# Second passes of a two-pass stick-breaking attention: one exp per step, and every other full step in reverse order

## What was changed

Three things are changed in the second passes. From the second step of a batch on, ScalarE waits for the whole step and does one exp of 2048 columns (1024 in a half step), which raises `w_rdy` by 2 at once, where two of half the size raised it by 1 each. Steps of full width without a diagonal, from the third of a batch on, are marked `back` in turns. In a `back` step TensorE does `tri`, then `carry`, then `scores`, with the accumulation started by `tri`; the other steps stay `scores`, `carry`, `tri`.

```diff
+        for b, bt in enumerate(batches):
+            back = False
+            for i in range(bt["n"]):
+                stp = steps[bt["s0"] + i]
+                whole = not stp["half"] and stp["diag"] is None and i > 1
+                back = whole and not back
+                stp["back"] = back
...
             # scores
-                                       rhs=QT[...], start=(pq == 0), stop=True, skip_group_check=True)
+                                       rhs=QT[...],
+                                       start=(pq == 0 and not (w == "B" and stp["back"])), stop=True, skip_group_check=True)
...
             # tri
-                                   rhs=cols(LW[...], 1, stp["half"]), start=False, stop=True, skip_group_check=True)
+                                   rhs=cols(LW[...], 1, stp["half"]), start=stp["back"], stop=True, skip_group_check=True)
...
             # pe_prog, second pass
                     keys_here(s, "B")
+                    if steps[s]["back"]:
+                        e.wait_ge(w_rdy, 2 * (s - 2) + 1)
+                        tri(s, 0)
+                        e.wait_ge(w_rdy, 2 * (s - 2) + 2)
+                        tri(s, 1)
+                        carry(s)
+                        for x in range(2):
+                            scores(s, z, x, "B").then_inc(arg_rdy, 1)
+                        continue
...
             # act_prog, second pass
                     half = steps[s]["half"]
+                    if steps[s]["i"] > 0:
+
+                        e.wait_ge(arg_rdy, 2 * s + 2)
+                        e.activation(out=cols(LW[:, s % RS, :], 4, half), in_=cols(second_pass_banks(s), 4, half), func=AF.Exp).then_inc(w_rdy, 2)
+                        continue
                     for x in range(2):
                         e.wait_ge(arg_rdy, 2 * s + x + 1)
```

More of the change, by code:

```diff
@@ L1066, in scores @@
                         ins = e.matmul(z[:, c0 + lo:c0 + 256], lhsT=KT[rh * 64:(rh + 1) * 64, sl, pp * 512 + j * 128:pp * 512 + (j + 1) * 128],
-                                       rhs=QT[rh * 64:(rh + 1) * 64, qs, pp * 256 + lo:pp * 256 + 256], start=(pq == 0), stop=True, skip_group_check=True)
+                                       rhs=QT[rh * 64:(rh + 1) * 64, qs, pp * 256 + lo:pp * 256 + 256],
+                                       start=(pq == 0 and not (w == "B" and stp["back"])), stop=True, skip_group_check=True)
                 if stp["diag"] is not None:
@@ L1109, in tri @@
                     ins = e.matmul(cols(z[:, g * 512:(g + 1) * 512], 1, stp["half"]), lhsT=negTri,
-                                   rhs=cols(LW[:, s % RS, g * 512:(g + 1) * 512], 1, stp["half"]), start=False, stop=True, skip_group_check=True)
+                                   rhs=cols(LW[:, s % RS, g * 512:(g + 1) * 512], 1, stp["half"]), start=stp["back"], stop=True, skip_group_check=True)
                 return ins
```

## The computation

```python
z = einsum('bhqd,bhkd->bhqk', qb, k) * scale
log_1m = where(visible, log_sigmoid(-z), 0)          # -softplus(z)
later = cumsum(log_1m, reverse=True) - log_1m        # over the keys behind
w = where(visible, exp(log_sigmoid(z) + later), 0)
out = einsum('bhqk,bhkd->bhqd', w, v)
```

## Baseline

| | before |
|---|---|
| time, median of 3 (lowest) | 1830.52 us (1828.38) |
| profiled execution: its own time, and its span | 1827.65 us, 1826.1 us |
| spans of the 8 cores | 1806.9 to 1826.1 us |
| TensorE matmul busy (PE) | 1685.5 us, 92% |
| ScalarE busy (ACT) | 1398.9 us, 77% |
| VectorE (DVE), GpSimd (POOL) busy | 29%, 22% |
| ScalarE, softplus (L1396) | x592, 543.0 us, idle before 36.5 us |
| ScalarE, exp (L1403) | x592, 522.2 us, idle before 15.5 us |
| granted TensorE clock, mean of this core | 0.970 |

### Profiler output for the unedited kernel

How to read it: one execution, slowest core, us unless ns; L and a number is a source line. 1 busy time by engine, 2 the same in 40 slices (tenths; PEclk the granted TensorE clock), 3 DMA queues, 4 the chain that set the end, 5 groups by cost and what they waited for, 6 DMA issues and landing times.

```text
span 1826.1 us, 38799 instructions; the slowest of 8 cores (1806.9 to 1826.1 us)
## 1 busy us (share of the span) xinstructions
PE 1685.5 (92%) x14192; PEld 741.4 (41%) x14192; DVE 529.8 (29%) x790; ACT 1398.9 (77%) x1681; POOL 403.0 (22%) x557
## 2 busy tenths in 40 slices
PE   3899999999999789999999999999999999999996
PEld 1344444443444334334334344343333344444445
DVE  2356665654000010223214132133023131222212
ACT  2455656544333589999999999999999999999991
POOL 2223232223443120012112021021002031112232
PEclk9899999999999779999999999999999999999999
DMA  9745555324653283365568375576425475667794
GB/s 190 214 139 162 151 162 153 104 80 93 118 109 94 83 172 122 111 164 101 159 163 171 107 172 125 150 187 140 129 92 134 113 172 150 134 150 151 155 197 90
DMA packets 264629, 253.89 MB, mean 139 GB/s; under 512 B 132896, under 2 KB 223136, under 8 KB 264320
## 3 DMA queue, kind: packets, MB, share of 16 engines
q0 software_dynamic: 138800, 94.14, 28.7%
q1 hardware_dynamic: 124928, 156.98, 28.6%
q10 hardware_dynamic: 720, 0.29, 0.1%
HBM read 241.13 MB, written 42.21 MB: 155 GB/s over the span
## 4 chain that ended last, share of the span: by engine, by line
PE 29%; ACT 25%; issue 11%; DMA 0%; DVE 0%; ACTq 0%; POOLq 0%; DVEq 0%; SPq 0%
ACT b_LW L1403 18%; PE b_Z L1066 10%; PE b_Z L1140 6%; ACT b_LW L1396 6%; PE b_Z L1100 4%; PE b_Z L1151 3%; PE b_Z L1160 3%; PE b_Z L1109 1%; PE b_Z L1071 1%; DMA b_V<-v_d 0%; PE b_Z L1120 0%; ACT L1398 0%; ACT L1389 0%; DVE b_base L1335 0%; ACT b_warm L1389 0%
## 5 line engine op out<-in xcount | busy, mean ns | idle before, releaser
L1396 ACT ACTIVATE b_LW<-b_Z 128x1024 bf16<-128x1024 f32 (+1 forms) x592 | 543.0, 984 | 36.5 <-PE b_Z L1066 18.0
L1403 ACT ACTIVATE b_LW<-b_Z 128x1024 bf16<-128x1024 f32 (+1 forms) x592 | 522.2, 979 | 15.5 <-PE b_Z L1109 14.6
L1066 PE MATMUL b_Z<-b_QT,b_KT 64*128 64x256 bf16 (+1 forms) x4736 | 416.3, 273 | 72.4 <-ACT b_LW L1396 32.6
L1066 PEld LDWEIGHTS b_Z<-b_QT,b_KT 64*128 64x128 bf16 x4736 | 161.0, 95 | 362.6 <-issue 353.2
L1109 PE MATMUL b_Z<-b_LW,b_cb 128*128 128x512 bf16 (+1 forms) x1184 | 294.3, 371 | 0.0
L1326 DVE CAST b_CS<-b_Z 128x512 bf16<-128x512 f32 (+1 forms) x127 | 79.2, 624 | 458.2 <-PE b_Z L1100 458.2
L83 PE MATMUL ps<-xwo,wt 128*128 128x512 bf16 x896 | 197.9, 381 | 4.7 <-ACT fo L693 3.9
L1002 POOL TENSOR_TENSOR f_mg<-f_m 128x512 bf16<-128x512 f32 (+1 forms) x40 | 41.9, 1048 | 599.6 <-DVE f_m L1293 598.7
L1140 PE MATMUL b_Z<-b_LW,b_V 128*64 128x256 bf16 (+1 forms) x2368 | 161.4, 280 | 7.4 <-DMA b_V<-v_d 5.6
L1109 PEld LDWEIGHTS b_Z<-b_LW,b_cb 128*128 128x128 bf16 x1184 | 92.1, 98 | 126.9 <-issue 59.9
L1328 DVE TENSOR_TENSOR b_CS<-b_Z,b_base 128x512 bf16<-128x512 f32 x152 | 104.9, 690 | 130.5 <-PE b_Z L1100 130.5
(11 more groups left out here) (103 smaller groups left out, 1436.2 us busy)
## 6 DMA issues: line engine op xcount, KB each, us to landing
b_KT<-kt_d SPq DMA_DIRECT2D x138, 512.0 KB, 4.3
b_V<-v_d SPq DMA_DIRECT2D x69, 512.0 KB, 4.9
xs<-hT SPq DMA_DIRECT2D x15, 2048.0 KB, 10.8
f_wr<-w_br POOLq DMA_DIRECT2D x37, 256.0 KB, 6.9
v_d<-vo POOLq DMA_DIRECT2D x65, 128.0 KB, 2.6
kt_d<-kto POOLq DMA_DIRECT2D x64, 128.0 KB, 2.0
g_d<-fo POOLq DMA_DIRECT2D x64, 128.0 KB, 2.1
f_wr<-w_out POOLq DMA_DIRECT2D x32, 256.0 KB, 6.2
```

The costliest lines, as they stand in the source:

```text
L1066: ins = e.matmul(z[:, c0 + lo:c0 + 256], lhsT=KT[rh * 64:(rh + 1) * 64, sl, pp * 512 + j * 128:pp * 512 + (j + 1) * 128], rhs=QT[rh * 64:( ...
L1396: e.activation(out=cols(LW[:, s % RS, x * 1024:(x + 1) * 1024], 2, half), in_=cols(first_pass_bank(x), 2, half), func=AF.Softplus).then_in ...
L1403: e.activation(out=cols(LW[:, s % RS, x * 1024:(x + 1) * 1024], 2, half), in_=cols(second_pass_banks(s)[:, x * 1024:(x + 1) * 1024], 2, ha ...
```

## A guess before measuring

The prediction took the joined handover of two four-bank sets to bound second-pass steps, 2.01 us in place of 1.84. Full steps 42 us, half steps 4 and batch ends 7, together about 50, gave 1880 us, range 1852 to 1902.

## Timing with the edit

Change in run time: +2.8%.

The kernel with the change takes 1881.2 us (median of 3, lowest 1877.38) against 1830.52 before: a ratio of 1.0279, 95% interval [1.0249, 1.0309]. It is slower by 50.7 us. The ratio is over fast executions alone (one of the three on each side was slow, at 1869.7 and 1921.72 us), so it need not be the quotient of the two medians.

The account below looks back on a forecast made before the run.

Parts of the forecast that it names:

- joined handover: Second passes: four banks filled wholly, then emptied wholly, only two such sets; 2.01 us a step in place of 1.84.
- The cycle: One set of four banks, second passes: 1.91 TensorE + 0.08 + 1.89 exp + 0.14 = 4.02 us for two steps.
- The gain on ScalarE: Second passes: a fixed cost of about 162 ns per exp is removed; one exp of 2048 takes about 1.89 us.
- The gain on TensorE: The reversed order gains only at seams between steps, where TensorE would now stand waiting.
- The sum: Whole kernel: 42 us on full steps, about 4 on half steps, 7 on batch ends; together about 50 us.
- the half steps: Half steps of the second passes: they add about 4 us.
- the ends of 17 batches: Each batch ends with an exp of 1.89 in place of 1.03 us, some 0.4 stays; 7 us.
- The way to no slowdown: Second passes: TensorE's part about 1.7 us, exp 0.1 shorter, step 1.83; near 1835 us; chance of within 2% 0.27.

## Looking back

### Why the prediction was right

The main cause of the 50.7 us is the joined handover of PSUM between TensorE and ScalarE in the second passes. A step's four banks are now filled whole before exp starts and emptied whole before the next scores go in, and there are only two such sets in the eight banks. One set's cycle is then the sum of everything, 1.92 us of TensorE + 0.08 to hand over + 1.89 us of exp + 0.13 to hand back, by the trace 4.03 us from one exp to the next of the same set; that is the time of two steps, 2.015 each, against 1.84 before. With the same two waits joined in the kernel before, its two short exps and its order kept, it took 1889.6 us, ratio 1.0332 [1.0297, 1.0366]: the waits alone cost what the change costs, and a little more. The prediction named this mechanism and its size per step; that its time, 1880 us, came within 2 us of the measured one is in part luck, as the sum below shows.

- **The cycle.** Forecast 4.02 us for two steps, measured 4.03, in pair after pair. Each of its terms held: the long exp 1.89 us (from a line through 594 ns at 512 columns and 1026 at 1024; mean measured 1876 ns), the handovers 0.08 and 0.14 (measured 0.08 and 0.13), TensorE's step 1.91 (measured 1.92).
- **The gain on ScalarE.** One exp of 2048 columns in place of two of 1024 does save: the second exp of a pair ends 3.65 - 1.88 = 1.77 us after the first, two short ones take 2 x 0.92 = 1.84. But 0.07 us of throughput can't show where a dependency of 4.03 us per pair binds. The Trainium skill's page "Perfetto Trace Analysis", section "Optimizing Scalar/DVE Operations", says that grouping into larger operations can improve throughput if the engine is saturated, and that where ScalarE or VectorE is not saturated but causes bubbles on other engines, breaking up instructions may let work finish sooner. The traces agree with both: before the change ScalarE's exps stood 0.92 us apart without a gap, and the larger operation saved 0.07 us per step on it; after the change ScalarE stands idle for 0.38 us per pair of steps and TensorE for 0.37 us, and the kernel with the two shorter exps is the faster one.
- **The gain on TensorE.** The reversed order was forecast to bring its saving just where TensorE would stand waiting. With the long exp alone, all steps in forward order, the kernel took 1881.87 us, ratio 1.0295 [1.0267, 1.0322], the same as with both. With the reversed order alone and short exps it took 1831.97 us, ratio 1.0027 [1.0012, 1.0042]: there the two exps of a step, 0.92 us each, hold it at 1.83, against 1.84 before. The two parts of the change lift two limits that lay within hundredths of each other, but one of the parts brings in a third limit above both.
- **The sum.** The prediction put 0.17 us on each of 247 full steps (42 us), 4 us on the half steps and 7 on the ends of 17 batches (0.4 each), and called it about 50 us; the three make 53. Between the two profiled cores the second passes grew by 48.5 us (45.0 in the first sixteen, 3.5 in the last). The step is the larger term, as forecast, at 0.175 us and over 255 full steps, 44.6 us: eight of the batches open with a half step, so the count of 247 was eight too low. That leaves 3.9 us for half steps and ends together, where 11 were put. A batch of 16 full steps shows it: it took 34.18 us in place of 31.36, 2.82 more, of which 15 x 0.175 = 2.6 are the steps, so that 0.2 remains where 0.4 was put. Some 5 us of the 53.5 by which the two spans differ lie outside the second passes and were not forecast; their cause stays open. So the small terms were too high, the addition too low and a part was missing, and these slips nearly cancel.
- **The way to no slowdown.** The prediction's rival was a cycle of 3.66 us, with TensorE's part at 1.7 and the long exp 0.1 us shorter than the line says. With the handovers these terms make 1.7 + 0.08 + 1.79 + 0.14 = 3.71, so its sum was slightly too low. Neither term came: the long exp took 1.88 us, and TensorE's part stayed at 1.92. The cycle that binds runs through the forward step, whose changes of matmul shape are all still inside it (the merged seams lie between steps), and in the stretch read the reverse step has slack.
- **Which half of the handover.** With the release to ScalarE joined alone the kernel took 1865.88 us, 1.0214 [1.0185, 1.0243], more than the 1845 to 1858 expected; with the freeing joined alone 1833.37 us, 1.0016 [1.0, 1.0031]. The release matters first, since it takes from ScalarE the 0.4 us by which the first half used to be ready earlier; the freeing, by these two runs and the one with both joined (1889.6 us), costs only once that slack is gone. What the expectation for the joined release missed was its time for two steps, 3.87 us in place of 3.8, and some 5 us outside the second passes.

### What to carry to other kernels

Before two instructions are merged across a buffer that two engines pass back and forth, add up one buffer set's whole cycle (fill, handover, emptying, handover) and divide it by the number of sets. If that exceeds the time that a step takes now, expect the merge to lose, whatever it saves on either engine: here it gave 2.015 us against 1.84, and the kernel lost 50.7 us although the long exp saved 0.07 us per step on ScalarE. When a profile shows two engines full that share such a buffer, ask first whether the handover in pieces is what lets them be full; in this kernel it was. The two halves of the handover did not add up here (37 us for the joined release, about 3 for the joined freeing, 61 for both), so judge each against the slack that it uses.

### What the runs showed of the hardware that was not expected

- The mean duration of an instruction can rise without a cost. With the reversed order alone, exps of 1024 columns had a mean of 1101 ns (1026 before), and still stood about 0.92 us apart. In the stretch read, the ends stand 0.917 us apart throughout while the starts run ahead of them, so the records only overlap more; the distance between ends is the cost.
- TensorE pays at a seam between matmuls of different shapes: eight `tri` in a row took 1.85 us, two separate runs of four 2 x 0.97, about 0.09 us for the one seam that is gone. The Trainium skill's page "TensorEngine Tiling (Array Packing)", section "Key Properties", says that changing the tiling mode drains TensorE. The number agrees in kind (`tri` multiplies over 128 rows, scores over 64, `carry` over 32); the runs here don't separate the drain from the other weights being loaded.
